# Two V tiles inside the eighth SSD pair, V groups transposed one tile later, weight loads ahead of a store, a chunk between the group norm's sums

## What was changed

- Pair 8 on TensorE holds all six chunks of the first two V tiles; ScalarE copies them raw to VG and UG within the pair and applies Gelu in place behind it. The weights of V tiles 2 and 3 are loaded and split within pair 8.
- TensorE does V tile 2, then transposes CST and group 0, then V tile 3; from there each group is transposed one tile later, the last behind the first u tile. ScalarE's square root for a group moves behind its reading of the next group's second tile, for the last group behind its reading of the first u and z tiles.
- The weight loads of the second u and z tiles stand ahead of the store of V's sample rows.
- One chunk of the third u tile stands on TensorE between the group norm's sums and the next product with VS, the other two behind it.
- VectorE's last copy to VS stands ahead of its wait for the last z tile and of eight subtractions.
- VG, UG, GVB and others lie at other addresses.

```diff
--- before.py
+++ after.py
@@ -179,6 +179,7 @@
     BT = at("BT", m_at, [P, 2, TOK])
     acs_at = r.at
     ACSROW = r("ACSROW", [HEADS_B, TOK])
+    xr_at = r.at
     XR = r("XR", [P, PADW])
     ACC = r("ACC", [P, CONVW])
     rows_at = r.at
@@ -212,14 +213,15 @@
     V = at("V", A_R3, [P, 8, 9 * P])
     YA = at("YA", A_R3, [P, 8, 9 * P])
     r = Region(A_R4, A_R5)
+    WS = r("WS", [P, A_GROUPS, P])
+    r = Region(xr_at, A_R5)
     VG = r("VG", [P, TOK])
+    UG = r("UG", [P, TOK])
     GVB = r("GVB", [P, A_GROUPS, 2 * P])
     VS = at("VS", r.at, [P, 9, P])
     SQV = r("SQV", [P, 9, 2 * P])
-    WS = r("WS", [P, A_GROUPS, P])
     WT = r("WT", [P, A_GROUPS, P])
     BSB = r("BSB", [P, A_GROUPS, P])
-    UG = r("UG", [P, TOK])
     ZG = r("ZG", [P, TOK])
     r = Region(c_phase, end - base)
     TMP = r("TMP", [P, TOK])
@@ -430,6 +432,8 @@
         state_in(7)
         decays_in(7)
         states_out(6)
+        load_w(tile_no(W_V, 1, 2), even(D + 2 * P))
+        load_w(tile_no(W_V, 1, 3), even(D + 3 * P))
         states_out(7)
         sp.wait_ge(S("cso"), 1)
         for j, dst in enumerate((conv_prompt, conv_sample)):
@@ -445,15 +449,17 @@
                      gmlp_bs[0:1].rearrange("a g k -> a (g k)").broadcast_to([P, A_GROUPS * P])) \
             .then_inc(S("gv_in"), 16)
         sp.dma_start(WS[:, :, :], gmlp_ws[0].rearrange("g i j -> i g j")).then_inc(S("gv_in"), 16)
-        with sp.Fori(1, 4) as i:
+        with sp.Fori(2, 4) as i:
             for j in range(2):
                 load_w(tile_no(W_V + j, 2, i), even(D + P * j + 2 * P * i))
         load_w(tile_no(W_UZ, 1, 0), even(0))
         load_w(tile_no(W_UZ, 1, 1), even(2 * D))
+        load_w(tile_no(W_UZ, 2, 1), even(P))
+        load_w(tile_no(W_UZ + 1, 2, 1), even(2 * D + P))
         sp.wait_ge(S("v_normed"), 4)
         sp.dma_start(gv_sample[0, 0].rearrange("t (k f) -> t k f", f=P), V[0:DEC, :, NB * P:]) \
             .then_inc(S("gv_stored"), 16)
-        with sp.Fori(1, 8) as t:
+        with sp.Fori(2, 8) as t:
             load_w(tile_no(W_UZ, 2, t), even(P * t))
             load_w(tile_no(W_UZ + 1, 2, t), even(2 * D + P * t))
 
@@ -586,7 +592,7 @@
         for w in range(W_XZ + 4):
             split_low(tile_no(w, 1, 0))
 
-        def pair_parts(t, g, project=True):
+        def pair_parts(t, g):
 
             u = t - 1
             for n, (j, q) in enumerate(DECAYS):
@@ -594,20 +600,18 @@
                 pool.wait_ge(S("mexp"), 6 * u + n + 1)
                 m = M[0:rows, j, b0:b0 + nb, 0:rows]
                 pool.tensor_tensor(m, m, CBT[0:rows, g, b0:b0 + nb, 0:rows], ALU.mult).then_inc(S("m"), 1)
-            if project:
-                split_low(tile_no(W_XZ + 2, 2, t))
+            split_low(tile_no(W_XZ + 2, 2, t))
             pool.wait_ge(S("yf"), 3 * u + 3)
             pool.wait_ge(S("c_read2"), times(tile_no(W_XZ + 1, 2, u), 1, 1))
             pool.tensor_tensor(YB[:, u, :], YB[:, u, :], YF, ALU.mult).then_inc(S("yb"), 1)
-            if project:
-                split_low(tile_no(W_XZ + 3, 2, t))
+            split_low(tile_no(W_XZ + 3, 2, t))
 
         with pool.Fori(1, 5) as t:
             pair_parts(t, 0)
         with pool.Fori(5, 8) as t:
             pair_parts(t, 1)
-        pair_parts(8, 1, project=False)
-        with pool.Fori(1, 4) as i:
+        pair_parts(8, 1)
+        with pool.Fori(2, 4) as i:
             split_lows([tile_no(W_V + j, 2, i) for j in range(2)])
         with pool.Fori(0, 8) as t:
             split_lows([tile_no(W_UZ + j, 2, t) for j in range(2)])
@@ -767,8 +771,9 @@
                 if project:
                     w = tile_no(W_XZ + i // 3, 2, t)
                     project_chunk(w, w, i % 3, HH, HL)
-                elif i in (1, 3, 5):
-                    project_chunk(tile_no(W_V, 1, 0), tile_no(W_V, 1, 0), i // 2, HH, HL)
+                else:
+                    v = tile_no(W_V + i // 3, 1, 0)
+                    project_chunk(v, v, i % 3, HH, HL)
                 if i == 0:
                     pe.wait_ge(S("conv_act"), 5 + u)
                     wait(pe, "yf", 3 * u)
@@ -821,19 +826,16 @@
         pair_steps(8, 1, project=False)
 
 
-        pe.wait_ge(S("yf"), 24)
-        turn(PB[3][0:6 * XBC_TILES, 0:P], CST[:, :, :].rearrange("p r t -> p (r t)")).then_inc(S("cst_turn"), 1)
-
-
-        def v_group(i):
+        def v_turns(i):
+
             vt = [tile_no(W_V + j, 2, i) for j in range(2)]
-            if not isinstance(i, int):
-                project(vt[0], vt[0], HH, HL)
-            project(vt[1], vt[1], HH, HL)
             wait(pe, "v_tok", 6 * i)
             pe.wait_ge(S("cso"), 1)
             for j, src in enumerate((VG, UG)):
-                pe.wait_ge(S("c_read2"), times(vt[j], 1, 1))
+                if isinstance(i, int) and i == 0:
+                    pe.wait_ge(S("v_gelu"), j + 1)
+                else:
+                    pe.wait_ge(S("c_read2"), times(vt[j], 1, 1))
                 for q, (b0, nb, rows) in enumerate(QUADS):
                     if j == 1 and q == 2:
                         pe.wait_ge(S("v_tok"), 6 * i + 1)
@@ -843,10 +845,20 @@
                                     src[:, (b0 + n) * P:(b0 + n) * P + rows])
                     last.then_inc(S("v_turn"), 1)
 
-        v_group(0)
-        with pe.Fori(1, 4) as i:
-            v_group(i)
+
+        v2, v3 = tile_no(W_V + 2, 1, 0), tile_no(W_V + 3, 1, 0)
+        project(v2, v2, HH, HL)
+        pe.wait_ge(S("yf"), 24)
+        turn(PB[3][0:6 * XBC_TILES, 0:P], CST[:, :, :].rearrange("p r t -> p (r t)")).then_inc(S("cst_turn"), 1)
+        v_turns(0)
+        project(v3, v3, HH, HL)
+        with pe.Fori(2, 4) as i:
+            vt = [tile_no(W_V + j, 2, i) for j in range(2)]
+            project(vt[0], vt[0], HH, HL)
+            v_turns(i - 1)
+            project(vt[1], vt[1], HH, HL)
         project(tile_no(W_UZ, 1, 0), tile_no(W_UZ, 1, 0), HH, HL)
+        v_turns(3)
         pe.wait_ge(S("gv_in"), 48)
         pe.wait_ge(S("v_tok"), 24)
         for g in range(A_GROUPS):
@@ -882,9 +894,17 @@
             if n == 5:
                 pe.wait_ge(S("gs_ms"), 1)
             mm(PB[(3, 4, 5, 6, 7, 3)[n]][:, 0:CH], ONES[:, :], RSY[:, g, c * CH:(c + 1) * CH]).then_inc(S("gs_mm"), 1)
+        u2, z2 = tile_no(W_UZ + 4, 1, 0), tile_no(W_UZ + 5, 1, 0)
+        project_chunk(u2, u2, 0, HH, HL)
         pe.wait_ge(S("gs_ms"), 6)
         spatial(0, 1)
-        with pe.Fori(1, 4) as i:
+        project_chunk(u2, u2, 1, HH, HL)
+        project_chunk(u2, u2, 2, HH, HL)
+        project(z2, z2, HH, HL)
+        spatial(1, 0)
+        project_uz(1, 1)
+        spatial(1, 1)
+        with pe.Fori(2, 4) as i:
             for j in range(2):
                 project_uz(i, j)
                 spatial(i, j)
@@ -1287,6 +1307,11 @@
                     act.wait_ge(S("fs_turn"), u + 1)
                     wait(act, "ssd_stored", 32 * u)
                     copy(FSO[:, :, :].rearrange("p j n -> p (j n)"), PB[5][:, 2 * P:4 * P]).then_inc(S("fs_out"), 1)
+                if not project:
+                    act.wait_ge(S("p_chunk"), 3 * (W_V + i // 3) + c + 1)
+                    copy((VG, UG)[i // 3][:, c * CH:(c + 1) * CH], PB[c][:, 0:CH]).then_inc(S(f"c_read{c}"), 1)
+                    if c == 2:
+                        split_high(tile_no(W_V + 2 + i // 3, 1, 0))
                 if project and i == 5:
                     act.wait_ge(S("yf"), 3 * t)
                     conv_silu(4 + t, XC)
@@ -1295,6 +1320,9 @@
         with order.loop(1, 8, 1) as t:
             pair_steps(t)
         pair_steps(8, project=False)
+        for j, t in enumerate((VG, UG)):
+            act.wait_ge(S(f"c_read{2}"), W_V + j + 1)
+            act.activation(t[:, :], t[:, :], ACT.Gelu).then_inc(S("v_gelu"), 1)
         act.wait_ge(S("cst_turn"), 1)
         copy(CSO[:, :], PB[3][0:6 * XBC_TILES, 0:P]).then_inc(S("cso"), 1)
         act.wait_ge(S("yb"), 8)
@@ -1306,14 +1334,21 @@
             order.fence()
             act.activation(x, x, ACT.Exp, scale=-0.5).then_inc(S(done), 1)
 
-        with order.loop(0, 4, 0) as i:
-            act.wait_ge(S("v_turn"), 6 * i)
-            for j, out in enumerate((VG, UG)):
-                w = tile_no(W_V + j, 2, i)
-                read_chunks(w, whole(out), ACT.Gelu)
-                split_high(tile_no(W_V + j + 2, 2, i))
+        def v_root(i):
             act.wait_ge(S("v_ms"), i + 1)
             act.activation(GSM[:, 2, 0:9], GSM[:, 2, 0:9], ACT.Sqrt).then_inc(S("v_rt"), 1)
+
+        def v_tile(i, j):
+            w = tile_no(W_V + j, 2, i)
+            read_chunks(w, whole((VG, UG)[j]), ACT.Gelu)
+            split_high(tile_no(W_V + j + 2, 2, i))
+
+        with order.loop(1, 4, 0) as i:
+            act.wait_ge(S("v_turn"), 6 * i - 3)
+            v_tile(i, 0)
+            act.wait_ge(S("v_turn"), 6 * i)
+            v_tile(i, 1)
+            v_root(i - 1)
 
         def inverse_root_chunks(n):
             for c in range(3):
@@ -1328,6 +1363,7 @@
 
```

(12 more changed lines are left out.)

## The program it belongs to

```
h = rmsnorm(x, g_pre)
proj = jnp.einsum('bld,de->ble', h, w_in)
u, v, za, zb, xbc, dt_raw = jnp.split(proj, EVEN_SPLITS, axis=-1)
ya, v_rows = gmlp_branch(u, v, za, ws, bs, gv)
yb, s_fin, new_ctx = ssd_branch(zb, xbc, dt_raw, ...)

def gmlp_branch(u, v, z, ws, bs, gv):
    u = jax.nn.gelu(u, approximate=False)
    v = rmsnorm(jax.nn.gelu(v, approximate=False).reshape(b, L, A_GROUPS, A_GROUP_DIM), gv)
    s = jnp.einsum('gij,bcjgk->bcigk', w, v.reshape(b, nc, n, A_GROUPS, A_GROUP_DIM))   # w: ws, masked
    s = s + bs[:, :n].T[None, None, :, :, None]
    return jax.nn.silu(z) * u * s, v

# end of ssd_branch: gate, then an rmsnorm over each of two groups of 512 columns
y = y.reshape(b, L, B_WIDTH) * jax.nn.silu(zb)
y = rmsnorm(y.reshape(b, L, B_GROUPS, B_WIDTH // B_GROUPS), g_ssd...)
```

## The kernel as it stood

| what | value |
|---|---|
| median of 3 runs | 1693.44 us (1692.62 to 1694.43) |
| the profiled execution's own time | 1693.86 us |
| its span | 1692.1 us |
| TensorE busy | 1602.7 us, 95% |
| VectorE, ScalarE, GpSimd busy | 48%, 40%, 28% |
| product into YB, GpSimd, pairs 6 and 7 | starts at 341.54 and 375.69 us, 34.15 apart |
| second V tile | starts at 407.58 us, after 4.26 us of idle TensorE |
| granted TensorE clock, 407.6 to 412.1 us | 0.50 |
| last matmul run of group 0's turns ends | about 423.5 us |
| turns of the last V group start | about 496.5 us |
| first matmul of the second u tile | 525.94 us |

### Profiler output for the unedited kernel

The page is one execution under the profiler, slowest core; times in us unless marked ns, Lnnn a source line. Parts: engine busy times, 40 slices in busy tenths (PEclk is TensorE's granted clock), DMA queues, the critical chain, the costliest instruction groups (busy, mean ns, idle before and its releaser), DMA issues.

```text
span 1692.1 us, 27165 instructions
## 1 busy us (share of the span) xinstructions
PE 1602.7 (95%) x9832; PEld 1482.4 (88%) x9832; DVE 807.3 (48%) x1730; ACT 669.4 (40%) x1219; POOL 468.9 (28%) x265
## 2 busy tenths in 40 slices
PE   5899999998999999999999999999999999997996
PEld 4899999998999999987867998988889898886895
DVE  5755677664983422463033644343434344344426
ACT  6433333232322322444255444454354444444211
POOL 1112454342211121255554221122212121114110
PEclk9999999999999999999999999999999999998998
DMA  5121122212102112145355565724232341301003
GB/s 143 39 65 56 56 68 86 66 43 67 38 25 66 38 37 62 38 161 200 125 177 103 66 174 44 69 41 67 42 57 57 44 73 37 69 31 51 26 28 102
DMA packets 143171, 120.00 MB, mean 71 GB/s; under 512 B 9810, under 2 KB 129268, under 8 KB 143116
## 3 DMA queue, kind: packets, MB, share of 16 engines
q1 hardware_dynamic: 141916, 114.93, 29.3%
q10 hardware_dynamic: 1200, 4.33, 0.6%
HBM read 100.58 MB, written 18.66 MB: 70 GB/s over the span
## 4 chain that ended last, share of the span: by engine, by line
PE 78%; DVE 7%; ACT 5%; issue 5%; POOL 2%; DMA 2%; SPq 0%; ACTq 0%; POOLq 0%; DVEq 0%
PE PB L672 72%; PE PB L676 6%; DVE NRML L1595 2%; POOL WL L568 1%; DMA WRAW<-in_w_out_even_dram 1%; ACT WH L1143 1%; ACT SB L1559 1%; DMA XS<-in_x_prompt_dram 1%; DVE YO L1595 1%; ACT L1149 1%; ACT L1490 1%; DVE O L1602 1%; ACT JUNK L1364 0%; ACT NRMH L1143 0%; POOL HL L654 0%
## 5 line engine op out<-in xcount | busy, mean ns | idle before, releaser
L672 PE MATMUL PB<-HH,WH 128*128 128x352 f32 x2064 | 686.2, 332 | 20.6 <-ACT XR L1163 6.0
L672 PE MATMUL PB<-HH,WL 128*128 128x352 f32 x2064 | 668.3, 324 | 0.0
L672 PE MATMUL PB<-HL,WH 128*128 128x352 f32 x2064 | 667.4, 323 | 0.0
L568 POOL TENSOR_TENSOR WL<-WRAW,WH 128x1024 fp32r<-128x1024 f32 x134 | 328.2, 2450 | 743.4 <-ACT WH L1143 743.4
L672 PEld LDWEIGHTS PB<-HH,WH 128*128 128x128 f32 x2064 | 392.1, 190 | 38.2 <-issue 26.1
L672 PEld LDWEIGHTS PB<-HL,WH 128*128 128x128 f32 x2064 | 393.3, 191 | 0.0
L672 PEld LDWEIGHTS PB<-HH,WL 128*128 128x128 f32 x2064 | 391.9, 190 | 0.0
L1143 ACT ACTIVATE WH<-WRAW 128x1024 fp32r<-128x1024 f32 x134 | 141.4, 1056 | 103.5 <-PE PB L672 68.5
L1559 ACT ACTIVATE SB<-SB,small 128x128 f32<-128x128 f32 (+8 forms) x72 | 53.8, 748 | 82.2 <-DVE small L1599 82.1
L672 PE MATMUL PB<-PT,VTOK 128*128 128x128 f32 (+2 forms) x624 | 81.9, 274 | 0.1
L672 PEld LDWEIGHTS PB<-PT,VTOK 128*128 128x128 f32 (+1 forms) x624 | 78.4, 192 | 1.0 <-issue 0.2
(11 more groups left out here) (249 smaller groups left out, 2117.0 us busy)
## 6 DMA issues: line engine op xcount, KB each, us to landing
WRAW<-in_w_out_even_dram SPq DMA_DIRECT2D x48, 512.0 KB, 3.5
WRAW<-in_w_in_even_dram SPq DMA_DIRECT2D x44, 512.0 KB, 3.8
WRAW<-in_w_in_odd_dram SPq DMA_DIRECT2D x32, 512.0 KB, 8.6
ACSB<-acs_rows SPq DMA_DIRECT2D x16, 528.0 KB, 4.9
NFB<-nf_rows SPq DMA_DIRECT2D x8, 656.0 KB, 3.9
XS<-in_x_prompt_dram SPq DMA_DIRECT2D x8, 512.0 KB, 6.1
X<-in_x_prompt_dram SPq DMA_DIRECT2D x8, 512.0 KB, 5.2
x_rows<-X ACTq DMA_DIRECT2D x8, 512.0 KB, 5.3
```

What stands on the lines that cost most here:

```text
L568: pool.tensor_tensor(WL[:, slot(w), :, :], WRAW[:, slot(w), :, :], WH[:, slot(w), :, :].bitcast(f32), ALU.subtract).then_inc(S("w_low"), 1)
L672: return pe.matmul(out, lhsT, rhs, start=start, stop=stop)
```

## Forecast, written ahead of the run

TensorE, busy 95% of the span, was taken to bound the kernel. The later u tile less two gains, +10.2 - 3.7 - 2.8 = +3.7 us, gave 1697.0 us; range 1689.5 to 1702.5.

## On the chip

The kernel now needs 0.54% more time.

The changed kernel took 1702.21 us (median of 5 runs, 1700.96 to 1704.63) against 1693.44 us before: a ratio of 1.0054 with a 95% interval from 1.0039 to 1.0069, 8.8 us slower; the time before, too, is the median of 5 runs. The profiled execution spans 1700.4 us, 8.3 more than the 1692.1 of before.

What follows compares the result with a forecast made beforehand.

Steps and rivals of the forecast that it cites:

- step 1: Pair 8 and the V tile moved into it: 6.2 us won, less 2.3 of half clock, 3.9 net.
- step 2: End of the V stage: spatial product starts at 532 behind some 12 us idle, next u tile 10.2 us later.
- step 4: Behind the V stage: chunk between the group norm's sums gains 3.7 us, early copy to VS 2.8.
- Step 3: Ahead of the second u tile: the early weight loads' 2.1 us is buried in the 10.2 us delay.
- The clock: TensorE behind its new waits: half clock costs 2.3 us after the early turns, 2.2 at the next u tile.

## Looking back

### Why the prediction was right in direction and less than half in size

**Forecast and outcome.** It said 3.7 us slower, 1697.0 (its own sum gives 1697.1); measured were 8.8 us slower (1702.21 against 1693.44, ratio 1.0054, interval 1.0039 to 1.0069). Slower was right, and the time lies just inside the stated range to 1702.5, but the size forecast is less than half of what came. Of the 4.6 us missing between the spans (8.3 against 3.7), 3.5 are step 1's, 0.6 step 2's and 0.5 step 4's.

**The main cause of the outcome.** TensorE got two new waits, 8.78 us inside the turns (transpositions) of V group 0 and 12.92 us ahead of the first product of WT and VS; with either one mended the kernel is still some 2 us slower than before (ratios 1.0014 and 1.0010), with both it is faster (0.9953). The longer one comes from VectorE. Its chain behind the last V turns (copies, squares, sum, two squares of YB, scaling, store, WT, VS) sets when TensorE may start its next product. From the start of those turns to the end of the copy to VS it took 24.0 us before (496.46 to 520.48) and 28.7 after (507.77 to 536.44): 2.4 more of waiting for the square root, 1.8 and 0.5 more in squares and scaling, which now meet more of GpSimd's splits of weights. Before, TensorE had two tiles of 11.5 us to do meanwhile; the change did the first of them ahead of the turns and left one, with the turns and a short wait 15.9 us in all, so TensorE stood idle for 12.92 us. With the chain shortened (root earlier, 5.3 us of unrelated squares done later) the wait fell to 4.86 us and the kernel from a ratio of 1.0054 to 1.0010.

**Step 1, the V tile put into pair 8: its gain was over-estimated, and this is the step that failed.** The prediction let 3.9 us of it survive. The work won was there: V tile 2 ended at 419.4, where the kernel before, without the turns of its first group, would have ended it near 433.1 (421.6 for tile 1, and 11.5). That is 13.7 us. But by the last V turns only 0.2 were left (507.77 against 496.46 and one u tile of 11.5). Of the 13.5 between, 12.9 are found: they were given back in 9.1 us of wait in group 0's turns (0.36 and 8.78), about 1.8 of low clock behind it, and two waits of 1.0 for ScalarE. The prediction had the chain of the wait right: the transposition of CST, the stores, the clearing of V and RSY, the copy out of bank 3. It timed it by the clearing alone, to about 429 us. It left out the loads of the V stage's small inputs (GVB, BSB and WS), which are issued behind the stores: VectorE waited 3.28 us more for WS, and TensorE's turns ended at 431.3, although the transposition itself came 1.0 us sooner than forecast. It also left out the two waits of 1.0: the square root now runs between the Gelu of one group and that of the next, the Gelu table's load (1.28 us, at 456.75 and 482.89) began only behind the turns, and TensorE's next tile needs the chunk that this Gelu frees. Turns 2.3 us later than forecast and 2.0 of these waits, less 0.5 for a cheaper clock, are 3.8, against the 3.5 by which the last turns missed their forecast of 504.3. With the transposition alone moved ahead of V tile 2 the 8.78 us wait became 0.33 and the kernel took 1694.89 us (ratio 1.0014).

**Step 2, the end of the V stage: right in kind, a little short, and wrong in its stress.** Forecast were 27.7 us from the last turns to the first product with VS, some 12 us of idle and the second u tile 10.2 later than before; measured were 28.8, 12.9 and 14.3. Of the 4.1 missing, 3.5 came from the last turns starting at 507.8 instead of 504.3, which is step 1. The prediction hung this wait on the last square root's new place behind the z tile. With the root alone put ahead of it, TensorE still waited 12.24 us and the kernel took 1703.74 us (ratio 1.0067): VectorE's wait of 2.4 us for the root was gone, but its scaling then met GpSimd's split of a weight tile and took 4.77 us instead of 3.17. The root is a small part of the chain; the rest is VectorE's own work. Turning the last group ahead of the u tile cured only part of it (1696.97 us, ratio 1.0029): VectorE was still on the group before, and TensorE waited 8.23 us inside the turns.

**Step 3, the early weight loads buried in the wait: right.** The wait of 2.1 us ahead of the second u tile is gone, and nothing is won: the splits of those two tiles end at 515.1 and 527.6 us, and VS comes at 536.4.

**Step 4, the chunk between the sums and the early copy to VS: about right.** Forecast were 6.5 us. With both back in their old places the kernel took 1706.83 us (ratio 1.0088), 5.8 more; from the first norm sum to the end its trace is 3.9 longer. In the changed kernel the delay of 14.5 us at the first sum (563.40 against 548.94) is 8.3 at the end of the span, a gain of 6.2. The forecast overlooked what an earlier TensorE meets next: from 700 us on it waits 6.0 us for the low parts of weights (WL), against 3.3 with both parts back in their old places and 3.7 before. That these 2.7 us are a consequence of the earlier arrival is argued, not tested, and why the three figures for the gain (3.9, 5.8 and 6.2) differ stays open; the changed kernel's runs differ by 3.7 us among themselves.

**The clock.** Forecast was a stretch at half clock behind each new wait. The granted clock was 0.58 from 430.6 to 435.0 and 0.64 from 536.6 to 541.5 us, so each cost an estimated 1.8 us, less than the 2.2 to 2.3 assumed.

### What to carry to other kernels

When TensorE gets work done earlier, follow what starts the next engine's chain: here the gain ended where a small transposition stood behind the tile that had been moved up, and again where a fixed chain of another engine had lost one of the two tiles that covered it. Before a hand-over is put later, subtract the work that remains behind it from the length of the consumer's whole chain; whatever is over is idle time, and moving one link of it (the square root) helps only if the chain does not simply meet its next limit. With both ends mended, the transposition first and unrelated squares moved out of the chain, the same idea took 1686.21 us, 0.9953 of the kernel before.

### What the runs showed of the hardware

In these traces a VectorE product of two SBUF tiles and a GpSimd product do not run side by side: one stands. Two squares of 128x1152 took 4.83 us beside a weight split (GpSimd's product that forms WL) and 2.99 in the kernel before, where only the last 0.5 us of a split met them, and two scaling products of that size took 2.63 us without one, 3.17 with the end of one and 4.77 with all of one; the difference of 2.1 is nearly the split's own 2.34 us. The split took 2.84 and 2.93 us where it began behind a product of VectorE. The changed kernel's own pair in the timeline:

```profile
511.43 4.83 DVE L1631 TENSOR_TENSOR SQV<-V 128x1152 f32 x2
...
512.21 2.84 POOL L574 TENSOR_TENSOR WL<-WRAW,WH 128x1024 fp32r<-128x1024 f32 x1 [11.73 <-ACT WH L1163]
```

The Trainium skill, SBUF — State Buffer, section Who interferes with whom, says that a VectorE instruction with two SBUF inputs contends with a GpSimd instruction that reads SBUF, and calls the port pair that they share an exclusive lock. The times here agree. It is why the earlier square root won next to nothing: of the 2.4 us saved, 1.6 went into the scaling that it had moved under the split.
